# A decoder step with top-2-of-8 experts on one core: the gate tile's and the up tile's products are issued in turn

## The chip, the core and the metric

The kernel runs on one NeuronCore of a Trainium2 chip. TensorE multiplies matrices and adds its results to PSUM, which has eight banks of 2 KiB per partition (512 fp32 values); VectorE (DVE in the profile), ScalarE (ACT) and GpSimd (POOL) work on what it leaves; SyncE (SP) issues most transfers. Each engine runs its own instructions in order, and semaphores tie the engines together. The metric is the time of one execution on the device, in microseconds; lower is better.

## The reference, cut to what matters

One inference step of a two-layer decoder for 512 prompt tokens and 8 sample tokens, width 1024. The second layer ends in experts:

```python
def swiglu(h, wg, wu, wd):
    return (jax.nn.silu(h @ wg) * (h @ wu)) @ wd

def moe_ffn(h, w_router, b_router, wg, wu, wd):
    ...                                   # softmax over 8 experts, the best two of each token, gates sum to 1
    for e in range(N_EXPERTS):
        y = y + gates[..., e:e + 1] * swiglu(h, wg[e], wu[e], wd[e])
    return y
```

`wg[e]` and `wu[e]` are 1024 x 1408, `wd[e]` is 1408 x 1024, all fp32.

## The kernel before, in words

Tokens are sorted to experts, and the experts' work is cut into jobs of C = 192 token slots of one expert. This input gives eight jobs; `expert_pe(j)` holds TensorE's part of one. The first seven run in a hardware loop, the eighth behind it (`expert_pe(last, True)`).

Products are made to nearly fp32 precision from a fast fp32r format: each fp32 operand is split into a high part and a low part, and three of the four cross products are summed. For a job, `ejx[:, k, 0, :]` holds the high parts of 192 token columns for the k-th slice of 128 inputs, `ejx[:, k, 1, :]` the low parts, side by side. A weight slice of 128 x 128 has its high part in `ewh` and its low part in `ewl`.

A job is 18 units of weights. Units u = 0 to 10 (KE = 11) are gate and up: each makes one tile of 128 gate outputs (t = 0) and one of 128 up outputs (t = 1), summed over k = 0 to 7 (KD = 8). For each tile and each k there are two products into one PSUM bank:

- the high one (line 2888): weights `ewh`, moving operand all 384 columns of `ejx[:, k]`, added to columns 0 to 383 of the bank;
- the low one (line 2891): weights `ewl`, moving operand the 192 high columns, added to columns 192 to 383 of the same bank.

So 16 products make the gate tile, then 16 make the up tile: 32 in a unit, 352 in a job, 2816 in all. Each product is preceded by its own weight load (PEld in the profile), which TensorE runs beside earlier products. The k = 0 high product opens the bank (`start=True`).

The tiles use the four banks `EB = [0, 1, 6, 7]` in turn: unit u takes two, unit u + 1 the other two, unit u + 2 the first two again. `eb_wait(j, n)` makes TensorE wait until VectorE has read what the bank held before. The last product of a tile raises `eg_done`.

Behind it, for each unit: VectorE adds the two 192-column halves of the gate bank to `esg` and those of the up bank to `eup` (`tile_sum`, line 2184) and frees the banks by `eb_free`; ScalarE takes silu of `esg` (line 1400), VectorE multiplies (line 2242), ScalarE and GpSimd split the result into `ea` (lines 1406, 876, 878). The weights for later units are prepared three units round: ScalarE rounds `eraw` to `ewh` (`expert_hi`, line 1348) once the unit that used the slot before has raised `eg_done` for both of its tiles, and VectorE makes `ewl` (`expert_lo`, line 2148). In VectorE's order, unit u is: the multiply of u - 2, `expert_lo` of u + 2, the gate sum of u, the up sum of u. In unit 1 it also moves the result rows of the job before (lines 2172 to 2177).

Behind the products of unit 10, TensorE transposes the rows of the next job into the four banks in the order 6, 7, 0, 1 (`rows_in`, lines 2844 and 2849), each after `eb_wait`; in the last job it is `selection` (line 2869). Banks 0 and 1 are those of unit 10's gate and up tiles. Then come the 7 units of the down product (lines 2337 to 2339, 2914, 2915; 512 columns each).

Elsewhere, `tile` (line 2351) makes the dense layers' products with 260 columns, line 2337 to 2339 under `whi` those of the memory K/V with 256, line 2812 the rows of the first job with 192, line 2490 the convolution with 128.

## Time and profile before

| | us |
|---|---|
| median of 3 runs | 1776.14 |
| lowest, highest | 1775.26, 1777.95 |
| span of the profiled execution | 1771.1 |
| TensorE busy in it | 1662.0 |
| VectorE busy in it | 958.5 |
| ScalarE busy in it | 742.6 |
| GpSimd busy in it | 540.0 |

The profile is of one execution. Its span runs from the first to the last instruction; the time on the device holds some 5 us more around it. A product's row has the time at which TensorE took it up and a modelled end, so that neighbours overlap: how fast products really follow one another is read from the distance between their starts. The lines of the page and of the trace that the prediction rests on stand further down in numbered groups.

### The profile page before, as it was taken

To read this page: it belongs to the slowest core of one execution; us is meant where nothing else is said; L and a number is where in the kernel's file an instruction comes from. 1 tells how busy PE (TensorE), PEld (TensorE's weight loads), DVE (VectorE), ACT (ScalarE), POOL (GpSimd) and SP (SyncE) were. 2 spreads that over 40 slices of the span, in tenths; PEclk is the share of its full clock that TensorE was granted. 3 is DMA by queue.
4 is the path that set the end of the run, shared out by engine and by line. 5 is a ranking of instruction groups with operands and counts; after the bars stand their busy time and mean duration, and the time that the engine had idled before them with its cause. 6 is when DMAs were issued, how large, how long until landed. Compare 5 with 4: busy or idle time off the path is not lost.

```text
span 1771.1 us, 28804 instructions
## 1 busy us (share of the span) xinstructions
PE 1662.0 (94%) x11188; PEld 1509.4 (85%) x11188; DVE 958.5 (54%) x1176; ACT 742.6 (42%) x971; POOL 540.0 (30%) x333
## 2 busy tenths in 40 slices
PE   6898888999999998989899997999999999999998
PEld 5898678999999998989566585989898998989896
DVE  6796555211111013231585625868686776868686
ACT  6355454222222123221554224445454544545454
POOL 1001232455544443332000130633241523324172
PEclk9899889999999999999898998999999999999999
DMA  6624202344455342222533415889879697987971
GB/s 203 128 78 151 71 2 71 96 136 137 148 148 190 114 153 71 84 83 72 195 128 82 137 56 142 266 239 274 221 232 257 215 298 200 282 215 235 255 250 50
DMA packets 346266, 281.94 MB, mean 159 GB/s; under 512 B 9505, under 2 KB 311117, under 8 KB 346055
## 3 DMA queue, kind: packets, MB, share of 16 engines
q1 hardware_dynamic: 324947, 251.09, 48.6%
q10 hardware_dynamic: 18084, 18.14, 3.1%
q0 software_dynamic: 3168, 11.80, 2.2%
q8 instruction: 43, 0.70, 0.2%
q14 instruction: 24, 0.20, 0.0%
HBM read 246.62 MB, written 35.10 MB: 159 GB/s over the span
## 4 chain that ended last, share of the span: by engine, by line
PE 79%; DVE 10%; ACT 4%; issue 3%; POOL 2%; DMA 1%; SPq 1%; ACTq 0%; DVEq 0%; POOLq 0%
PE ps L2351 35%; PE ps L2888 14%; PE ps L2891 6%; PE ps L2337 3%; PE ps L2338 3%; PE ps L2339 3%; PE ps L2915 2%; PE ps L2914 2%; DVE cT L1629 2%; PE ps L2490 2%; DVE wlo L1506 1%; PE ps L2319 1%; PE ps L2665 1%; DVE zc L1970 1%; PE ps L2500 1%
## 5 line engine op out<-in xcount | busy, mean ns | idle before, releaser
L2888 PE MATMUL ps<-ejx,ewh 128*128 128x384 f32 x1408 | 403.0, 360 | 3.7 <-DVE ejx L2162 1.9
L2148 DVE TENSOR_TENSOR ewl<-eraw,ewh 128x2048 fp32r<-128x2048 f32 (+1 forms) x144 | 304.1, 2112 | 153.8 <-ACT ewh L1348 153.7
L1348 ACT ACTIVATE ewh<-eraw 128x2048 fp32r<-128x2048 f32 (+1 forms) x144 | 255.2, 1773 | 257.4 <-PE ps L2891 150.3
L2891 PE MATMUL ps<-ejx,ewl 128*128 128x192 f32 x1408 | 353.1, 251 | 0.0
L2351 PE MATMUL ps<-hh,whi 128*128 128x260 f32 x1504 | 312.2, 289 | 21.7 <-DVE hl L1870 16.5
L2351 PE MATMUL ps<-hl,whi 128*128 128x260 f32 x1504 | 307.9, 287 | 0.0
L2351 PE MATMUL ps<-hh,wlo 128*128 128x260 f32 x1504 | 307.8, 287 | 0.0
L876 POOL TENSOR_TENSOR ea<-eat,ea 128x128 fp32r<-128x128 f32 x88 | 171.7, 1951 | 340.2 <-ACT ea L1406 340.0
L2888 PEld LDWEIGHTS ps<-ejx,ewh 128*128 128x128 f32 x1408 | 265.2, 188 | 7.1 <-issue 7.1
L2891 PEld LDWEIGHTS ps<-ejx,ewl 128*128 128x128 f32 x1408 | 269.9, 192 | 0.0
L2351 PEld LDWEIGHTS ps<-hh,whi 128*128 128x128 f32 x1504 | 238.2, 193 | 24.8 <-issue 16.0
L2351 PEld LDWEIGHTS ps<-hl,whi 128*128 128x128 f32 x1504 | 237.2, 193 | 0.0
L2351 PEld LDWEIGHTS ps<-hh,wlo 128*128 128x128 f32 x1504 | 237.1, 193 | 0.0
L767 POOL TENSOR_TENSOR wlo<-raw,whi 128x2048 fp32r<-128x2048 f32 x36 | 166.0, 4611 | 110.7 <-ACT whi L1206 72.8
L1903 DVE TENSOR_TENSOR tmp<-ps,rstd 128x520 f32<-128x520 f32 x44 | 30.7, 700 | 198.7 <-PE ps L2351 194.9
L761 POOL TENSOR_TENSOR wlo<-raw,whi 128x2048 fp32r<-128x2048 f32 x13 | 59.6, 4582 | 175.7 <-ACT whi L938 175.7
L2351 PE MATMUL ps<-acth,whi 128*128 128x260 f32 x352 | 72.2, 287 | 4.1 <-POOL actl L808 4.1
L2351 PE MATMUL ps<-acth,wlo 128*128 128x260 f32 x352 | 71.7, 285 | 0.0
L2351 PE MATMUL ps<-actl,whi 128*128 128x260 f32 x352 | 71.6, 285 | 0.0
L808 POOL TENSOR_TENSOR actl<-tmp,acth 128x520 f32 (+1 forms) x22 | 29.2, 1328 | 138.1 <-ACT acth L1177 138.1
L2337 PE MATMUL ps<-ewh,ea 128*128 128x512 f32 x176 | 70.3, 399 | 0.0
L2915 PE MATMUL ps<-ewl,ea 128*64 128x512 f32 x176 | 70.0, 398 | 0.0
(438 smaller groups left out, 2571.9 us busy)
## 6 DMA issues: line engine op xcount, KB each, us to landing
eraw<-in_w_gate_e SPq DMA_DIRECT2D x88, 512.0 KB, 4.8
eraw<-in_w_up_e SPq DMA_DIRECT2D x88, 512.0 KB, 6.0
eraw<-in_w_down_e SPq DMA_DIRECT2D x64, 512.0 KB, 5.9
eraw<-in_w_down_e SPq DMA_DIRECT2D x48, 256.0 KB, 2.9
xs<-zero ACTq DMA_DIRECT2D x10, 1152.0 KB, 4.8
raw<-in_w_gate_d SPq DMA_DIRECT2D x22, 512.0 KB, 4.0
raw<-in_w_up_d SPq DMA_DIRECT2D x22, 512.0 KB, 5.2
raw<-in_w_down_d SPq DMA_DIRECT2D x16, 512.0 KB, 4.5
```

The costliest lines, as they stand in the source:

```text
L761: e.tensor_tensor(out=wlo[:, s, :], in0=raw[:, s, :], in1=whi[:, s, :].bitcast(F32), op=ALU.subtract).then_inc(w_lo, 1)
L767: e.tensor_tensor(out=wlo[:, s, :], in0=raw[:, s, :], in1=whi[:, s, :].bitcast(F32), op=ALU.subtract).then_inc(w_lo, 1)
L876: e.tensor_tensor(out=ea[:, m, C + CB:2 * C], in0=eat[:, m % 2, 0:P], in1=ea[:, m, 0:P].bitcast(F32), op=ALU.subtract)
L1348: e.activation(ewh[:, s, 0:n], eraw[:, u % RAW, 0:n], ACT.Copy).then_inc(ew_hi, 1)
L2148: e.tensor_tensor(ewl[:, s, 0:n], eraw[:, u % RAW, 0:n], ewh[:, s, 0:n].bitcast(F32), ALU.subtract)\
L2337: e.matmul(dst, w_hi_, x_hi, start=first, stop=False, skip_group_check=check)
L2338: e.matmul(dst, w_hi_, x_lo, start=False, stop=False, skip_group_check=check)
L2339: return e.matmul(dst, w_lo_, x_hi, start=False, stop=last, skip_group_check=check)
L2351: ins = e.matmul(ps[:, 2 * q + h, 0:HALF], w, xx[:, k, h * HALF:(h + 1) * HALF], start=opens, stop=closes)
L2888: e.matmul(ps[:, q, 0:2 * C], ewh[:, s, o:o + P], ejx[:, k, :, :].rearrange("p h n -> p (h n)"), start=(k == 0), stop=(k == KD - 1), skip_ ...
L2891: ins = e.matmul(ps[:, q, C:2 * C], ewl[:, s, o:o + P], ejx[:, k, 0, :], start=False, stop=(k == KD - 1), skip_group_check=True)
L2915: ins = e.matmul(ps[0:CB, 2 + c, :], ea[:, k, P:C], wlm, start=False, stop=(k == KE - 1), skip_group_check=True)
```

## The change

In a gate/up unit TensorE waits for both banks at the start, and then issues the 32 products in another order. In a first pass over k, the gate tile's high product alternates with the up tile's low product; in a second pass, the gate tile's low product alternates with the up tile's high one. The up bank is now opened by its low product (`start=True` on 192 columns), and its first high product finds columns 0 to 191 unwritten. Both tiles end in the last two products, which raise `eg_done` once each. Nothing else differs: the same products with the same operands, the same number of waits, the same work on the other engines.

```diff
-                        for t in range(2):
-                            eb_wait(j, 2 * u + t)
-                            q = EB[eb_at(2 * u + t)[0]]
-                            for k in range(KD):
-
-                                o = k * 2 * P + t * P
-                                e.matmul(ps[:, q, 0:2 * C], ewh[:, s, o:o + P],
-                                         ejx[:, k, :, :].rearrange("p h n -> p (h n)"), start=(k == 0),
-                                         stop=(k == KD - 1), skip_group_check=True)
-                                ins = e.matmul(ps[:, q, C:2 * C], ewl[:, s, o:o + P], ejx[:, k, 0, :], start=False,
-                                               stop=(k == KD - 1), skip_group_check=True)
-                            ins.then_inc(eg_done, 1)
+                        eb_wait(j, 2 * u)
+                        eb_wait(j, 2 * u + 1)
+                        gq, uq = EB[eb_at(2 * u)[0]], EB[eb_at(2 * u + 1)[0]]
+
+                        def high(q, k, t, first, last_):
+                            o = k * 2 * P + t * P
+                            return e.matmul(ps[:, q, 0:2 * C], ewh[:, s, o:o + P],
+                                            ejx[:, k, :, :].rearrange("p h n -> p (h n)"), start=first, stop=last_,
+                                            skip_group_check=True)
+
+                        def low(q, k, t, first, last_):
+                            o = k * 2 * P + t * P
+                            return e.matmul(ps[:, q, C:2 * C], ewl[:, s, o:o + P], ejx[:, k, 0, :], start=first,
+                                            stop=last_, skip_group_check=True)
+
+                        for k in range(KD):
+                            high(gq, k, 0, k == 0, False)
+                            low(uq, k, 1, k == 0, False)
+                        for k in range(KD):
+                            gate_done = low(gq, k, 0, False, k == KD - 1)
+                            up_done = high(uq, k, 1, False, k == KD - 1)
+                        gate_done.then_inc(eg_done, 1)
+                        up_done.then_inc(eg_done, 1)
```

## Rows read from the trace of the kernel before

**Rows 1.** The page: the span, and TensorE's busy time, share and instructions.
```profile
span 1771.1 us, 28804 instructions
PE 1662.0 (94%) x11188; PEld 1509.4 (85%) x11188; DVE 958.5 (54%) x1176; ACT 742.6 (42%) x971; POOL 540.0 (30%) x333
```
**Rows 2.** The page: the chain that ended last, by line.
```profile
PE ps L2351 35%; PE ps L2888 14%; PE ps L2891 6%; PE ps L2337 3%; PE ps L2338 3%; PE ps L2339 3%; PE ps L2915 2%; PE ps L2914 2%; DVE cT L1629 2%; PE ps L2490 2%; DVE wlo L1506 1%; PE ps L2319 1%; PE ps L2665 1%; DVE zc L1970 1%; PE ps L2500 1%
```
**Rows 3.** The page's groups: count | busy us, mean ns | idle before, releaser.
```profile
L2888 PE MATMUL ps<-ejx,ewh 128*128 128x384 f32 x1408 | 403.0, 360 | 3.7 <-DVE ejx L2162 1.9
L2891 PE MATMUL ps<-ejx,ewl 128*128 128x192 f32 x1408 | 353.1, 251 | 0.0
```
**Rows 4.** Windows: stretch, us busy (instructions), clock share, DMA share, GB/s; TensorE.
```profile
1200.00:1240.00 40.00, 40.00 (x283) 1.00 0.95 274
```
**Rows 5.** Timeline inside unit 0 of the second job: start us, duration us, engine.
```profile
1200.10 0.25 PE L2891 MATMUL ps<-ejx,ewl 128*128 128x192 f32 x1
1200.11 0.19 PEld L2888 LDWEIGHTS ps<-ejx,ewh 128*128 128x128 f32 x1
1200.19 0.36 PE L2888 MATMUL ps<-ejx,ewh 128*128 128x384 f32 x1
1200.21 0.19 PEld L2891 LDWEIGHTS ps<-ejx,ewl 128*128 128x128 f32 x1
1200.39 0.25 PE L2891 MATMUL ps<-ejx,ewl 128*128 128x192 f32 x1
1200.39 0.19 PEld L2888 LDWEIGHTS ps<-ejx,ewh 128*128 128x128 f32 x1
```
**Rows 6.** Timeline: 128-column products (x16) and 192-column products (x8), each run merged.
```profile
182.73 1.95 PE L2490 MATMUL ps<-ushift,wring 128*128 128x128 f32 x16
1107.74 1.06 PE L2812 MATMUL ps<-oh,hth 128*128 128x192 f32 x8
```
**Rows 7.** Timeline: 256 columns, one bank, first and last of eleven; 260 columns, two banks.
```profile
29.74 0.28 PE L2338 MATMUL ps<-wlo,hmh 128*128 128x256 f32 x1
...
30.94 0.28 PE L2339 MATMUL ps<-whi,hml 128*128 128x256 f32 x1
...
100.26 0.40 PE L2351 MATMUL ps<-hh,whi 128*128 128x260 f32 x2
```
**Rows 8.** Timeline, 512 columns: three in a bank, a bank change, then two banks alternating.
```profile
1745.58 0.39 PE L2337 MATMUL ps<-ewh,ea 128*128 128x512 f32 x1
...
1746.04 0.39 PE L2339 MATMUL ps<-ewh,ea 128*128 128x512 f32 x1
1746.26 0.39 PE L2914 MATMUL ps<-ewh,ea 128*128 128x512 f32 x1
...
1749.94 0.62 PE L2932 MATMUL ps<-flo,eye 128*128 128x512 f32 x2
```
**Rows 9.** Timeline of VectorE: a unit's two sums, in unit 0 and in unit 10.
```profile
1203.24 0.56 DVE L2184 TENSOR_REDUCE eup<-ps 128x192 f32<-128x384 f32 x1 [0.36 <-PE ps L2891]
...
1248.35 0.55 DVE L2184 TENSOR_REDUCE esg<-ps 128x192 f32<-128x384 f32 x1
1248.82 0.55 DVE L2184 TENSOR_REDUCE eup<-ps 128x192 f32<-128x384 f32 x1
```
**Rows 10.** Timeline of TensorE at the end of that unit 10, and the next rows' transposes.
```profile
1248.46 0.25 PE L2891 MATMUL ps<-ejx,ewl 128*128 128x192 f32 x1
1248.55 1.31 PE L2844 MATMUL ps<-ident,gtok 128*128 128x128 f32 x8
...
1249.42 0.20 PEld L2844 LDWEIGHTS ps<-ident,gtok 128*128 128x128 f32 x2 [0.26 <-DVE eup L2184]
```
**Rows 11.** Timeline: unit 2's up sum, unit 4's first product, the last job's wait.
```profile
1215.11 0.54 DVE L2184 TENSOR_REDUCE eup<-ps 128x192 f32<-128x384 f32 x1
...
1216.69 0.36 PE L2888 MATMUL ps<-ejx,ewh 128*128 128x384 f32 x1
...
1717.72 0.55 PE L2869 MATMUL ps<-ident,ohd 128*128 128x128 f32 x3 [2.13 <-DVE esg L2184]
```

## The prediction, made before the changed kernel was run

> **What bounds the kernel now.** I read the page's busy times first: TensorE has work in 94% of the span [rows 1]. The chain that ended last then says where it counts: 20% of the span lies on lines 2888 and 2891, the products that the change reorders [rows 2]. Their groups show 1408 of each and almost no idle time before them, 3.7 and 0.0 us [rows 3]. A window inside a job shows TensorE busy for all of 40.00 us at a granted clock of 1.00, which is the 2.4 GHz level [rows 4]. So in the gate and up units nothing but the rate at which products follow one another sets the time, and the question is what sets that rate. Busy times can't say (they overlap); starts can. From one low product to the next, 1200.10 to 1200.39, a pair takes 0.285 us (ten such pairs give the third digit; 1408 of them make 401 us, which is the 403.0 busy of line 2888) [rows 3, 5].
>
> **Why a pair takes 0.285 us.** A column's price comes from two sizes. The eleven 256-column products start 0.120 apart ((30.94 - 29.74) / 10) [rows 7]. From 1745.58 to 1746.04 the 512-column ones take 0.46 for two, and over the three steps to 1746.26 0.227 each [rows 8]. That is 0.107 us for 256 columns, 0.418 ns a column, and some 0.013 us per product beside the columns. A 384-column product should then keep TensorE for 0.120 + 128 x 0.000418 = 0.173 us. Small products don't go by that: 128-column ones start (1.95 - 0.275) / 15 = 0.112 apart, 192-column ones (1.06 - 0.27) / 7 = 0.113 [rows 6], though 192 columns at 0.418 ns are only 0.080. Both wait for the same thing, their weights: within a pair the load for the low product starts 0.10 to 0.11 after the load for the high one [rows 5], so a load keeps the loader that long. A product that follows a 192-column one thus finds its weights only 0.112 after that one began. The pair is 0.173 + 0.112 = 0.285 us, which is what is measured. Nothing is left over for a bank.
>
> The start distances alone would mislead here: low to high is 0.09 and high to low 0.20 [rows 5], as if the low product stood 0.04 behind the high one whose bank it shares. But the high product is recorded at 1200.19, while its weights, whose load began at 1200.11, need until 1200.22. Its length shows it too: 0.28 for 256 columns and 0.39 for 512 give 0.335 for 384, and it is 0.36, some 0.025 more; the low one's 0.25 is not lengthened [rows 5, 7, 8].
>
> **The same for banks alone.** Three 256-column products into one bank: 0.120 apart. The 260-column ones alternate between two banks: two recorded as 0.40 with 0.28 for one, 0.12 apart, four columns (0.002) more [rows 7]. At 512 columns the step that changes banks (1746.04 to 1746.26) is 0.22, those within a bank 0.23, and the alternating pair (0.62 - 0.39) 0.23 [rows 8]. The 128-column products add to the very same columns nine times in a row at 0.112 [rows 6].
>
> **Part one, the order of the products.** Per unit still 16 high and 16 low, each with its own load. By the sums above a product's cost hangs on its own columns and on how long the next load is covered: 16 x 0.173 + 16 x 0.112 = 4.56 us a unit before and after. In the middle of a unit two low products now meet and at its end two high ones; after a low one it is 0.112 and after a high one 0.173 whatever comes next, so this is nothing either. I take 0 us. What the trace doesn't show is two products of unequal width meeting in different banks; bounds from the nearest rows: if all that a high product seems to hold back its low neighbour went, beyond the usual 0.013, a pair would lose 0.025 us, 1408 x 0.025 = 35 us; if a change of bank cost what 0.62 - 0.39 = 0.23 has over 0.227, 0.003 x 2816 = 8.4 us. I take the value between, zero, as the 0.285 comes out without either.
>
> The Trainium skill, "TensorE: Matmul & The Clock Gate", section "Back-to-back issue gap", gives columns / 2.4 ns plus 2.5 ns for a product alone at full clock: 0.1625 + 0.0825 = 0.245 us for a pair. An estimate from that page would leave 0.040 us a pair unexplained, 56 us in 1408, for something like the bank to hold. The trace disagrees with it already where no small product takes part, with 0.227 at 512 columns against the page's 0.216.
>
> **Part two, both tiles end together.** The gate tile's last product moves from the middle of the unit to the place before the last. VectorE's gate sum waits for it; behind that wait stand, in VectorE's queue, the up sum, the multiply and the next `expert_lo`, and for these wait ScalarE's silu and TensorE's bank and weight waits. In before the gate sum used little of its head start, since `expert_lo` stood ahead of it: it began at 1248.35, and the unit's last product ended at 1248.46 + 0.25 = 1248.71 [rows 9, 10]. Now it can't begin before the last low product has ended, which is 0.09 + 0.36 - 0.25 = 0.20 before the unit's end [rows 5], plus 0.04 until VectorE starts (1203.24 after an end at 1203.20) [rows 9]: 1248.55, or 0.20 later; the up sum follows 0.47 behind as before, 0.20 later too. Within a job this is hidden. In steady units VectorE then waits over 1 us for ScalarE anyway. The tightest place is unit 2, where result rows delay the sums: the up sum ends at 1215.65 and unit 4 needs the bank at 1216.69 [rows 11], 1.04 us, of which 0.2 goes. Moving the up bank's wait to the unit's start costs nothing for the same reason; it would begin to cost if VectorE came 0.8 us later still.
>
> At a job's end it is on the path. The transposes into banks 0 and 1 wait for exactly these two sums: the fourth pair already stands 0.26 us for the up sum, whose end (1249.37) is followed by the load at 1249.42 [rows 9, 10]. With the up sum 0.20 later this pair, and all behind it, comes 0.20 later. Seven jobs: 7 x 0.20 = 1.4 us. In the last job VectorE is 2 us behind, and TensorE waits 2.13 us for it [rows 11]; the 0.2 that VectorE picks up in unit 1 may stay: 0 to 0.2. Together +1.5 us.
>
> The Trainium skill, "Perfetto Trace Analysis", section "Matmuls", says that independent groups should rotate through banks so that reading one out overlaps the next group's products. That speaks against this change, which ends two groups at once. Were the gate sum wholly pushed behind the up sum's old start, 0.47 us a job, it would cost eight times 0.47, 3.8 us; the trace bears out 0.20.
>
> **Sum.** 1771.1 + 0 + 1.5 = 1772.6 us of span; the median lies 5.0 above the profiled span, and 1776.14 + 1.5 = 1777.6.
>
> **Rivals.** (A) The bank does hold the low product back. For it: high to low is 0.20 where 384 columns take 0.16, and no row has a 384-column product followed by another into part of its columns. Against it: the load rows, and 0.173 + 0.112. It would give 1776.1 - 35 + 1.5 = 1743; if only a part of it is real, anything from 1743 up to 1772. Chance 0.14. (By the 56 us estimated from that page of the Trainium skill it would be 1722.) (B) A change of bank has a price of its own. For it: the alternating 512-column pair at 0.23 against 0.227; against it: 260 and 256 columns. It would add up to 8.4 us at 0.003 us a product, 1786, and decides from 0.0007 us a product on, where 2816 of them and the 1.5 us pass 3.6 us. Chance 0.10. (C) VectorE's later sums cost more at the job's end, for instance because the third pair of transposes waits for the gate sum and the fourth again for the up sum: 8 x 0.47 = 3.8 us, 1780. Chance 0.06. (D) The order does nothing at all, not even at the job's end: 1776. This lies within my own case.
>
> **How the numbers follow.** A difference of 0.2%, 3.6 us, is about what a measurement of this kernel can tell from no change. My case and D have 0.70, from 1773 to 1779.7. Faster: A, 0.14, less its smallest part. Slower: B and C, 0.16. The range leaves out A, and takes in B and C nearly whole: 1772.6 to 1785.5. Faster 0.14, same 0.70, slower 0.16.
>
> **What would show it.** Right: in a window inside a job low-to-low and high-to-high starts stay 0.285 us apart, a unit 4.55; the gate sum starts 0.2 later against the unit's end; the wait ahead of the transposes is longer by some 0.2 each job. Wrong by A: pairs at 0.26 or less and high to low near 0.17 while low to high stays. Wrong by B: pairs at 0.287 and more. If the clock share in the jobs fell below 1.00, all of this would be off.

## The result, and the profile after

The changed kernel takes 1781.13 us, the median of nine runs (1778.15 to 1783.78), beside 1776.14 us for the kernel before, the median of nine (1772.69 to 1779.49). The ratio is 1.0027 with a 95% interval of 1.0018 to 1.0037: slower by 3.2 to 6.6 us. The forecast was +1.5 us, to be seen as no change (a difference under 0.2%, 3.6 us), in a range from 1772.6 to 1785.5. The time lies inside the range, but the change is slower by more than that 0.2%.

The page of the changed kernel, with its span and TensorE's share (it answers to [rows 1]), and then the groups of the high and the low products, which answer to [rows 3] (count | busy us, mean ns | idle before):

```profile
span 1779.3 us, 28884 instructions
PE 1669.8 (94%) x11188; PEld 1515.4 (85%) x11188; DVE 963.3 (54%) x1176; ACT 743.2 (42%) x971; POOL 540.9 (30%) x333
```

```profile
L2888 PE MATMUL ps<-ejx,ewh 128*128 128x384 f32 x1408 | 404.4, 361 | 4.4 <-issue 2.4 <-DVE ejx L2162 2.0
L2894 PE MATMUL ps<-ejx,ewl 128*128 128x192 f32 x1408 | 341.4, 253 | 0.0
```

Both kernels have 11188 products. What differs on the page is small, and it can mislead: the high line's busy time grew by 1.4 us, and the low line's fell by 11.7 us, while the kernel became slower. Rows of pipelined products overlap, and starts must be read instead. The one difference that is not in the times is the number of instruction rows, 80 more: the change calls for as many waits as before, but they take more rows. This comes back below. The chain that ended last has the shares of [rows 2] for the products that lead it, 14% and 6% for the two changed lines. A window of 40 us within a job has a granted clock of 1.00 as before, to be read beside [rows 4] (stretch, busy, busy and count of TensorE, clock, DMA share, GB/s):

```profile
1208.00:1248.00 40.00, 40.00 (x281) 1.00 0.90 266
```

**A yardstick that chance touches less.** The profiled spans differ by 8.2 us (1771.1 and 1779.3), but part of that is chance. The view of one line's instructions gives their first and last start: count, shortest, median and longest ns, then the stretch. First before, then before once more (from the eighth run below), then after:

```profile
L2888 PE MATMUL ps<-ejx,ewh x1408: 358/358/660, 1119.2 to 1714.5; 128*128 128x384 f32 x176
```

```profile
L2888 PE MATMUL ps<-ejx,ewh x1408: 358/358/443, 1121.1 to 1716.4; 128*128 128x384 f32 x176
```

```profile
L2888 PE MATMUL ps<-ejx,ewh x1408: 333/361/657, 1123.1 to 1724.6; 128*128 128x384 f32 x176
```

The experts' first product came at 1119.2 and 1121.1 in two executions of the very same kernel, and between 1117.2 and 1124.9 in all kernels run here, though nothing ahead of it was touched: that is chance, about 4 us either way. From the first to the last high product, however, both executions of before took 595.3 us. Up to the last product, high or low, it is 595.6 us in both (595.58 and 595.57 by the trace's starts, which it holds to the nanosecond) and 601.4 after: +5.9 us, all in the part that was changed. The rest of the 8.2 is 4.0 ahead of the experts, less 1.7 behind them.

The first job is still open to chance. In the first execution of before its unit 0 took 6.06 us, since TensorE's granted clock was at its lower level there for a part of it (a mean of 0.74); in the second that unit took 4.61, and TensorE stood 1.19 us at the start of unit 6 for a sum of VectorE. That the two first jobs agree (79.27 and 79.22 us) is a coincidence. The changed kernel is like the first execution of before in this (6.12 us, a mean clock of 0.74), so the two can be compared.

**Where the 5.9 us are.** By first products a job of the middle takes 77.72 us before (1276.15 to 1353.85 and its like) and 78.49 after. The 0.77 is made of three terms.

First, the pace inside a unit. It was 4.551 us before and is 4.593 to 4.600 now, in every unit but the first of a job. The timeline of the changed kernel's unit 3 in the third job has a first pass (high gate, low up), a meeting of two low products in the middle, and a second pass (low gate, high up); a row with x2 is two neighbours merged (start us, duration us, engine):

```profile
1295.78 0.36 PE L2888 MATMUL ps<-ejx,ewh 128*128 128x384 f32 x1
...
1297.49 0.36 PE L2888 MATMUL ps<-ejx,ewh 128*128 128x384 f32 x1
1297.68 0.36 PE L2894 MATMUL ps<-ejx,ewl 128*128 128x192 f32 x2
1297.88 0.36 PE L2888 MATMUL ps<-ejx,ewh 128*128 128x384 f32 x1
...
1299.62 0.37 PE L2888 MATMUL ps<-ejx,ewh 128*128 128x384 f32 x1
1299.91 0.54 PE L2888 MATMUL ps<-ejx,ewh 128*128 128x384 f32 x2
```

From 1295.78 to 1297.49 lie six pairs of the first pass: 1.71 us, 0.285 each, the old pace, although every product goes to another bank than its neighbour. Then two low products (the x2 of 1297.68), and from 1297.88 to 1299.62 again six pairs: 1.74 us, 0.290 each. The two high products that meet at 1299.91 and the next unit's first pass are at the old pace again. So half of the pairs cost 0.0055 us more: 8 x 0.0055 = 0.044 a unit, nearly 0.5 a job of 11 units. From a job's first gate product to the first transpose behind its units it is 50.12 before and 50.61 after; over the eight jobs this makes 3.9 us.

Second, the end of a job. After, TensorE's transposes of the next job's rows, the two sums they wait for, and the first down product behind them (to be read beside [rows 9, 10]):

```profile
1253.78 0.56 DVE L2184 TENSOR_REDUCE esg<-ps 128x192 f32<-128x384 f32 x1 [0.15 <-PE ps L2894]
1253.78 1.51 PE L2844 MATMUL ps<-ident,gtok 128*128 128x128 f32 x8
1254.25 0.55 DVE L2184 TENSOR_REDUCE eup<-ps 128x192 f32<-128x384 f32 x1
1254.39 0.20 PEld L2844 LDWEIGHTS ps<-ident,gtok 128*128 128x128 f32 x2 [0.25 <-DVE esg L2184]
1254.86 0.20 PEld L2844 LDWEIGHTS ps<-ident,gtok 128*128 128x128 f32 x2 [0.26 <-DVE eup L2184]
1255.87 0.50 PE L2337 MATMUL ps<-ewh,ea 128*128 128x512 f32 x1
```

And the same point before, whose transposes began at 1248.55 [rows 10]:

```profile
1250.43 0.50 PE L2337 MATMUL ps<-ewh,ea 128*128 128x512 f32 x1
```

From the first transpose to the first down product it was 1250.43 - 1248.55 = 1.88, and is 1255.87 - 1253.78 = 2.09 (2.08 by the third digit). That is the +0.20 that was forecast. Its form is nearly the forecast one: the gate sum now waits for the low product, and the transposes wait twice. The added wait (0.25) stands ahead of the third pair, for the gate sum; the fourth pair's wait for the up sum is as long as before (0.26), only later.

Third, something that the prediction has no term for. Between a job's last down product and the next job's first gate product (the turn, from here on), before:

```profile
1275.52 0.40 PE L2915 MATMUL ps<-ewl,ea 128*64 128x512 f32 x1
1276.15 0.41 PE L2888 MATMUL ps<-ejx,ewh 128*128 128x384 f32 x1 [0.24 <-issue]
```

and after:

```profile
1280.92 0.40 PE L2926 MATMUL ps<-ewl,ea 128*64 128x512 f32 x1
1281.66 0.41 PE L2888 MATMUL ps<-ejx,ewh 128*128 128x384 f32 x1 [0.35 <-issue]
```

0.638 us became 0.744 (0.63 and 0.74 in the rows), and the idle time named "issue" grew from 0.24 to 0.35: TensorE waited for its own sequencer. The seven turns of before lie between 0.637 and 0.695, those of after all at 0.744 to 0.745, so that the seven together cost 0.6 us more.

Together: 3.9 for the pace, 7 x 0.20 = 1.4 for the jobs' ends and 0.6 for the turns make 5.9 us, which is what was measured (the down products between them take the same to 0.1). The open questions are what makes the second pass slower, whether the change of banks has a part in it, and what the 0.106 is.

### The profile page after: what moved, and what is told of

It reads as the page before. It is cut to its first block, busy times and chain, and to the rows that moved or that the text cites. A ratio compares the mean times of both kernels' runs of the same rounds, so it can differ in the third digit from the quotient of the medians.

```text
span 1779.3 us, 28884 instructions
## 1 busy us (share of the span) xinstructions
PE 1669.8 (94%) x11188; PEld 1515.4 (85%) x11188; DVE 963.3 (54%) x1176; ACT 743.2 (42%) x971; POOL 540.9 (30%) x333
## 4 chain that ended last, share of the span: by engine, by line
PE 79%; DVE 11%; ACT 4%; issue 3%; DMA 1%; SPq 1%; POOL 1%; ACTq 0%; DVEq 0%; POOLq 0%
PE ps L2351 35%; PE ps L2888 14%; PE ps L2894 6%; PE ps L2337 3%; PE ps L2338 3%; PE ps L2339 3%; PE ps L2926 2%; PE ps L2925 2%; DVE cT L1629 2%; PE ps L2490 2%; DVE wlo L1506 1%; PE ps L2319 1%; PE ps L2665 1%; PE ps L2812 1%; PE ps L2716 1%
## 5 line engine op out<-in xcount | busy, mean ns | idle before, releaser
L2894 PE MATMUL ps<-ejx,ewl 128*128 128x192 f32 x1408 | 341.4, 253 | 0.0
L2888 PEld LDWEIGHTS ps<-ejx,ewh 128*128 128x128 f32 x1408 | 259.4, 189 | 7.8 <-issue 7.8
```

The source lines that it names most:

```text
L2888: return e.matmul(ps[:, q, 0:2 * C], ewh[:, s, o:o + P], ejx[:, k, :, :].rearrange("p h n -> p (h n)"), start=first, stop=last_, skip_grou ...
L2894: return e.matmul(ps[:, q, C:2 * C], ewl[:, s, o:o + P], ejx[:, k, 0, :], start=first, stop=last_, skip_group_check=True)
```

## The experiments

Each kernel's stretch from the experts' first to their last gate or up product is a better measure than its time, since it leaves out the chance ahead of the experts. All of them in one table, the stretches by starts to the nanosecond; "unit" is a steady unit of the middle jobs. Of the twelve runs only the first and the eleventh were timed more than once, and they have a ratio below; the other times are of one execution each and say little by themselves:

| kernel | stretch, us | against 595.6 | unit, us | time, us |
|---|---|---|---|---|
| before / before again | 595.6 / 595.6 | 0 | 4.551 | 1776.14 / 1776.27 |
| after | 601.4 | +5.9 | 4.593 to 4.600 | 1781.13 |
| second pass high first | 597.9 | +2.4 | 4.553 | 1780.01 |
| low first, one bank | 603.5 | +7.9 | 4.640 | 1778.41 |
| waits and ends alone | 600.4 | +4.8 | 4.551, two jobs 4.640 | 1782.90 |
| the same again | 599.9 | +4.3 | 4.551 | 1779.67 |
| low reads the next slice | 595.6 | 0.0 | 4.551 | 1770.90 |
| two lows meet, one bank | 599.3 | +3.7 | 4.593 to 4.600 | 1777.14 |
| one wait fewer | 595.7 | +0.1 | 4.551 | 1776.34 |
| eight highs, eight lows | 598.3 | +2.7 | 4.587 | 1777.59 |
| one meeting a job | 595.7 | +0.1 | 4.550 to 4.553 | 1775.71 |
| transposes reordered | 595.6 | +0.1 | 4.551 | 1775.07 |
| other meeting moved | 598.9 | +3.4 | 4.593 or 4.547 | 1778.83 |

**1. The second pass with the high product first.** Banks alternate in both passes, and the waits and the ends are those of the change. The two lows no longer meet in the middle of a unit; they meet one product before its end (gate lows 6 and 7), right ahead of the two highs that meet there. The edit is against the changed kernel:

```diff
                         for k in range(KD):
+                            if k < KD - 1:
+                                high(uq, k, 1, False, False)
                             gate_done = low(gq, k, 0, False, k == KD - 1)
-                            up_done = high(uq, k, 1, False, k == KD - 1)
+                        up_done = high(uq, KD - 1, 1, False, True)
```

> The changed kernel, with the second pass issued as high (up tile) then low (gate tile) of the same slice k, but for the last slice, where the low one comes first so that both tiles still end in the last two products. In the trace of the changed kernel the first pass keeps the old pace (0.2845 us a pair) and only the second is slow (0.290), a unit 4.594 instead of 4.551. Theory S (slices): a pair costs some 5.5 ns more when the product that follows a high one takes its moving operand and weights from the next slice k instead of the same one. It expects the pair in the second pass back at 0.2845 and a unit at 4.55 to 4.56, so 8 x 11 x 0.04 = 3.6 us less than the changed kernel. Theory B (banks): it is slow because in the second pass the high products add to the bank that was opened by low ones and the low ones to columns that high ones have written in the other pass; the order within a slice changes nothing, a unit stays at 4.59. Both expect the job's end and the loop's turn as in the changed kernel (+0.20 and +0.10 us a job).

Measured: 1780.01 us against 1777.19, ratio 1.0013 (1.0004 to 1.0023). Its timeline in the third job: the two high products that meet at a unit's end, then the next unit's end, with the two lows that meet just ahead of its highs:

```profile
1291.67 0.54 PE L2888 MATMUL ps<-ejx,ewh 128*128 128x384 f32 x2
...
1296.03 0.36 PE L2894 MATMUL ps<-ejx,ewl 128*128 128x192 f32 x2
1296.23 0.53 PE L2888 MATMUL ps<-ejx,ewh 128*128 128x384 f32 x2
```

4.56 a unit (4.553 by the third digit). The job's end (2.08) and the turn (0.744) are those of after, and a job takes 78.04. So products that alternate between two banks all through a unit run at the pace of before; the pace was lost to the order in which wide and narrow products meet. The lows do meet here too, but the highs meet right behind them, and there are no alternating pairs between the two meetings in which a slower pace could show. What is left, +2.4 us of stretch, is near the 1.4 + 0.6 = 2.0 us of the other two terms.

**2. The low product first, in one bank.** The kernel before with each pair turned round; no bank alternates within a tile, and no two equal products meet anywhere in a job.

```diff
-                                e.matmul(ps[:, q, 0:2 * C], ewh[:, s, o:o + P],
-                                         ejx[:, k, :, :].rearrange("p h n -> p (h n)"), start=(k == 0),
+                                e.matmul(ps[:, q, C:2 * C], ewl[:, s, o:o + P], ejx[:, k, 0, :], start=(k == 0),
                                          stop=(k == KD - 1), skip_group_check=True)
-                                ins = e.matmul(ps[:, q, C:2 * C], ewl[:, s, o:o + P], ejx[:, k, 0, :], start=False,
+                                ins = e.matmul(ps[:, q, 0:2 * C], ewh[:, s, o:o + P],
+                                               ejx[:, k, :, :].rearrange("p h n -> p (h n)"), start=False,
```

> The kernel before, tile by tile in one bank each, with the two products of a slice in the other order: low (which now opens the bank), then high. No two banks alternate. Theory S: every high product is now followed by the low one of the next slice, so all 16 pairs of a unit pay 5.5 ns, a unit 4.55 + 0.09 = 4.64 us. Theory B: a unit stays at 4.55, since each tile stays in its bank. The job's end and the loop's turn stay as before in both.

The timeline, with the first low product of two neighbouring units, in the first job and in the third:

```profile
1134.19 0.25 PE L2888 MATMUL ps<-ejx,ewl 128*128 128x192 f32 x1
1138.74 0.25 PE L2888 MATMUL ps<-ejx,ewl 128*128 128x192 f32 x1
...
1290.85 0.25 PE L2888 MATMUL ps<-ejx,ewl 128*128 128x192 f32 x1
1295.49 0.25 PE L2888 MATMUL ps<-ejx,ewl 128*128 128x192 f32 x1
```

4.55 in the first job, 4.64 in the third and in all the others: 16 pairs at 0.2845 or 16 at 0.290. One kernel, the same instructions, two paces, and each lasts through a whole job. Products of 384 and 192 columns in turn thus have two self-keeping rhythms, and something at a job's start picks one. Of the +7.9 us in the table 1.5 are not the pace's: the first unit of the first job took 7.62 us, with a mean granted clock of 0.58 over it, where before's had 0.74 and took 6.06.

**3. Waits and ends of the change, products as before.** Both bank waits at the unit's start; both signals at its end, the first on the last high product.

```diff
+                        eb_wait(j, 2 * u)
+                        eb_wait(j, 2 * u + 1)
                         for t in range(2):
-                            eb_wait(j, 2 * u + t)
...
-                                e.matmul(ps[:, q, 0:2 * C], ewh[:, s, o:o + P],
+                                hi_ = e.matmul(ps[:, q, 0:2 * C], ewh[:, s, o:o + P],
...
-                            ins.then_inc(eg_done, 1)
+                        hi_.then_inc(eg_done, 1)
+                        ins.then_inc(eg_done, 1)
```

> The kernel before with its order of products, but with the change's waits and ends: both banks are waited for at the unit's start, and both rises of eg_done stand on the last two products. My theory of the job's end: the unit stays at 4.551, the stretch from the last gate/up product to the first down product is 0.2 us longer a job, as in the changed kernel (1.88 to 2.08). A rival, that this wait comes from the other order of products (a high product ahead of the transposes), expects 1.88. The turn of the loop (0.64 before, 0.75 after) is open: if it hangs on where the waits stand it is 0.75, if on the order or the placing of the code it may stay at 0.64.

Its page counts 28884 instruction rows, as the change's does. The timeline: the first high products of two neighbouring units in the first job, the same in the third, and a job's end:

```profile
1140.33 0.36 PE L2889 MATMUL ps<-ejx,ewh 128*128 128x384 f32 x1
1144.97 0.36 PE L2889 MATMUL ps<-ejx,ewh 128*128 128x384 f32 x1
...
1297.36 0.36 PE L2889 MATMUL ps<-ejx,ewh 128*128 128x384 f32 x1
1301.91 0.36 PE L2889 MATMUL ps<-ejx,ewh 128*128 128x384 f32 x1
...
1333.77 1.63 PE L2844 MATMUL ps<-ident,gtok 128*128 128x128 f32 x8
1333.88 0.56 DVE L2184 TENSOR_REDUCE esg<-ps 128x192 f32<-128x384 f32 x1 [0.22 <-PE ps L2889]
...
1335.96 0.50 PE L2337 MATMUL ps<-ewh,ea 128*128 128x512 f32 x1
```

Three readings. The turn is 0.743 here too (0.743 to 0.790 over the seven), with the products of before: the 0.106 belongs to where the waits stand, not to the products. The first transpose to the first down product takes 2.19, which is 0.1 more than was expected of it: the gate's signal sits on the last high product here, which ends 0.09 before the unit does, where in the change it sits on a low one that ends 0.20 before. Against the first transpose the gate sum begins 0.20 earlier before, at the same time in the change and 0.11 later here, and the price is 0, 0.20 and 0.31: it follows the time at which the first sum can begin, which is what the forecast's step says. And the first and the last job ran at 4.64 a unit, the six between at 4.551, in the very order of before. That was not expected by anything.

**4. The low product reads another slice.** Both products of a pair read the same slice of `ejx`, before and in the change. Here the low product reads the next slice (the low part of the sums is then over wrong pairs of slices).

```diff
-                                ins = e.matmul(ps[:, q, C:2 * C], ewl[:, s, o:o + P], ejx[:, k, 0, :], start=False,
+                                ins = e.matmul(ps[:, q, C:2 * C], ewl[:, s, o:o + P], ejx[:, (k + 1) % KD, 0, :], start=False,
```

> The kernel before, where the low product of slice k takes the moving operand of slice k + 1 (of 8, round): its weights, order and banks are as before. The result of the experts is not the reference's: their low part is summed over the wrong pairs. Theory S splits: if the cost lies in the moving operand's slice, each pair's low product now reads another slice than the high one ahead of it, and the next high one the same, so a unit is 4.64 us; if it lies in the order of the weight loads, 4.55. Theory B expects 4.55.

Measured: 4.551 a unit in every job (unit 3 of the third job starts at 1287.84 and unit 4 at 1292.39), and a stretch of 595.6: which slice is read has no part in it.

**5. Two lows meet, in one bank.** The gate tile goes low 7, high 0, low 0, ... low 6, high 7, and the up tile as before: two lows meet at the gate tile's start, two highs between the tiles, and banks alternate nowhere.

```diff
...
+                            if t == 0:
+                                low(KD - 1, True)
+                                for k in range(KD - 1):
+                                    high(k)
+                                    low(k)
+                                ins = high(KD - 1, last_=True)
+                            else:
+                                for k in range(KD):
+                                    high(k, k == 0)
+                                    ins = low(k, last_=(k == KD - 1))
```

> The first four runs felled theory S: in the run with only the waits and ends changed, jobs 0 and 7 ran at 0.290 us a pair (4.64 a unit) and jobs 1 to 6 at 0.2845 (4.55) with one and the same order; with low first, job 0 ran at 4.55 and jobs 1 to 7 at 4.64. New theory P (pace): a chain of high and low products has two paces, 0.2845 and 0.290 us a pair, keeps the one it is in, and takes the slow one after two low products in a row and the fast one after two high ones. This kernel has no alternating banks and keeps high then low of the same slice; in each gate tile the low product of slice 7 is issued first (opening the bank), right behind a low one, and the high one of slice 7 last, right ahead of the up tile's first high one. P expects the gate tile slow and the up tile fast, a unit 4.59, as in the changed kernel. S (slices) and B (banks) both expect 4.55.

The two lows that meet at a unit's start, the two highs in its middle, the next unit's lows:

```profile
1291.80 0.36 PE L2893 MATMUL ps<-ejx,ewl 128*128 128x192 f32 x2
...
1294.03 0.54 PE L2887 MATMUL ps<-ejx,ewh 128*128 128x384 f32 x2
...
1296.40 0.36 PE L2893 MATMUL ps<-ejx,ewl 128*128 128x192 f32 x2
```

The gate tile takes 2.343 us and the up tile 2.250 (2.344 and 2.256 in most other units), 4.593 to 4.600 together: the change's unit to the third digit, with no alternation of banks. Together with the first run this settles the question of the banks from both sides: alternation all through a unit costs nothing where no meeting of lows stands ahead of a chain of pairs, and such a meeting without alternation costs all of the pace that the change lost.

**6. One wait fewer.** Before, without the bank waits of unit 0 (the four waits ahead of it cover those banks).

```diff
-                            eb_wait(j, 2 * u + t)
+                            if u > 0:
+                                eb_wait(j, 2 * u + t)
```

> The kernel before without the bank waits of unit 0 inside the tiles, which repeat two of the four waits just ahead of them. The turn of the loop, from the last down product to the next job's first product, was 0.64 us before and 0.74 to 0.75 in all three kernels that have one wait more ahead of unit 0's first product. If a wait there costs 0.1 us, the turn is now 0.53 us; if the 0.1 came from the placing of the code, it stays near 0.64. The pace inside the units: 4.55 under all theories, unless the start of a job can set it.

Its timeline at the turn into the third job:

```profile
1278.91 0.40 PE L2916 MATMUL ps<-ewl,ea 128*64 128x512 f32 x1
1279.55 0.41 PE L2889 MATMUL ps<-ejx,ewh 128*128 128x384 f32 x1 [0.24 <-issue]
```

The turn stayed at 0.638: a miss. The page still counts 28804 instruction rows, as for before, so no row went away with the two waits. The packed trace shows why. It holds the rows of TensorE's sequencer too, which the timeline leaves out, and a wait row can hold two waits: the row that lost one of the dropped waits stayed for its other one. Between the last down product and the first gate product there are five sequencer rows before and in this kernel, and six in the change and in the third run. The sixth is a wait row, and the row behind it starts 0.106 us after it. TensorE has 135 wait rows before and 215 in the change, which are the 80 rows more. So the 0.106 us is one more wait row, taken while nothing is queued ahead of it. The run that was to take a row away didn't, so this rests on the rows themselves and on the kernels with the sixth row (0.743 and more) and without it (0.637 to 0.695).

**7. Eight highs, then eight lows**, in one bank and into the same columns, to measure the two terms of the pair by themselves.

```diff
...
+                            for k in range(KD):
+                                high(k, k == 0)
+                            for k in range(KD):
+                                ins = low(k, last_=(k == KD - 1))
```

> The kernel before with each tile's eight high products first and then its eight low ones, in its one bank. It measures the two terms of the prediction by themselves: a product that follows a high one is put at 0.173 us, one that follows a low one at 0.112 (weights). Then a unit is 16 x 0.173 + 16 x 0.112 = 4.56 us, as before. If the two products of a pair cost each other something that a row of equals doesn't pay, it is less: with 0.109 after a low one (as transposes show) 4.51. If one bank or the same columns again at once had a price (theory B, or the rival of the prediction that a bank holds a product back), the low ones would stand further apart than 0.113 or the high ones further than 0.173.

Its timeline in one tile: seven of the highs merged, the eight lows, and the next tile's first high:

```profile
1293.01 1.38 PE L2887 MATMUL ps<-ejx,ewh 128*128 128x384 f32 x7
1294.23 1.03 PE L2893 MATMUL ps<-ejx,ewl 128*128 128x192 f32 x8
1295.10 0.36 PE L2887 MATMUL ps<-ejx,ewh 128*128 128x384 f32 x1
```

High to high is 0.1733 steadily, low to low 0.109 to 0.117 with a mean of 0.111. Both terms of the sum, 0.173 and 0.112, are right for products among their equals, and eight products that add to the same columns at that rate leave nothing for a bank. But the terms don't simply add up: a unit takes 4.587 us and not the expected 4.56. Where a tile's highs follow the lows of the tile before, the first highs start 0.201, 0.176 and 0.182 apart before 0.1733 is reached; the second low comes 0.088 after the first and gives back a part of it.

**8. Before again**, to see what one kernel's two executions differ by.

> The kernel before, unchanged, profiled a second time. Theory P: the pace of a job is set where it starts and then kept. If the start's timing sets it by chance, some jobs may now stand at 4.64 a unit; if the code sets it, all eight jobs stand at 4.55 again. The stretch ahead of the experts, which the change doesn't touch, ended at 1119.2 in the first profile and between 1117.2 and 1124.9 in the others; this run says how much of that is chance.

Its stretch is the second of the three rows on the yardstick: 595.3 for the high products both times, with a start that is 1.9 us later, and all jobs at 4.55. The first job reached the same length in another way, as said there.

**9. One meeting a job.** Unit 0 is high-low, the others are low-high: two lows meet once in a job.

```diff
+                                for part in ((0, 1) if u == 0 else (1, 0)):
+                                    opens = k == 0 and part == (0 if u == 0 else 1)
...
```

> The kernel before, each tile in its one bank; unit 0 of a job is issued high then low as before, units 1 to 10 low then high. So each job has one meeting of two low products, between units 0 and 1, and none of two high ones. Theory P: that meeting sets the slow pace and nothing sets it back, so units 1 to 10 of all eight jobs take 4.64 us, in job 0 too, where the run with low first from the start kept 4.55. If instead the pace of a job were set where the job starts (the loop's turn, or code outside the loop), job 0 would stay at 4.55. In unit 0 the old pace, 4.55 to 4.60.

Its timeline at the start of unit 1, where the lows meet, and at the start of unit 2, in the third job:

```profile
1283.49 0.36 PE L2895 MATMUL ps<-ejx,ewl 128*128 128x192 f32 x2
...
1288.15 0.25 PE L2895 MATMUL ps<-ejx,ewl 128*128 128x192 f32 x1
```

The lows meet at 1283.49, and unit 2 starts 4.57 after the second of them, which began at 1283.578: the meeting's own unit takes 4.574, the later ones 4.550 to 4.553. The old pace survived the meeting. A theory by which a meeting of two lows always brings the slower pace is refuted.

**10. The third kernel once more.**

> The kernel with only the waits and ends changed, a second time. It ran jobs 0 and 7 slow (4.64) and jobs 1 to 6 fast (4.55). If the pace a job starts with is set by its code and its first wait, the same jobs are slow again; if it is chance, others may be, or none. The stretch from the last gate/up product to the first down product again 2.19 to 2.20 us.

Measured: all eight jobs at 4.551, the first (unit 3 from 1136.45 to 1141.01) and the last too. The slower pace of two jobs in the third run was chance. The wait at the job's end (2.19 to 2.20) and the turn (0.743) were the same again. The stretch is 4.3 longer than before's, of which 7 x 0.31 for the jobs' ends and 0.6 for the turns, 2.8 together, are theirs; the other 1.5 lies in the first job (1119.77 to 1200.93, 81.2 us beside 79.3 before), and there in unit 0, which took 7.58 us beside 6.06. The windows over that unit, here and then before (stretch, busy, busy and count of TensorE, clock, DMA share, GB/s), show why:

```profile
1119.70:1127.40 7.70, 7.63 (x33) 0.58 0.77 204
```

```profile
1119.10:1125.20 6.10, 6.04 (x32) 0.74 0.87 232
```

The granted clock has two levels, full and half (2.4 and 1.2 GHz). A mean of 0.58 over 7.70 us is 6.5 us at the half level, 0.74 over 6.10 is 3.2: the 3.3 us more at half speed cost some 1.6. This is the clock and not the kernel.

**11. Transposes reordered**, on the kernel before: the small transposes of tiles 0 and 1 ahead of the large ones of tiles 2 and 3, to fill the wait of 0.26 us [rows 10].

```diff
-                for c in range(4):
-                    q = EB[eb_at(2 * KE + c)[0]]
-                    eb_wait(j, 2 * KE + c)
+                for pair_ in ((0, 1), (2, 3)):
+                    for c in pair_:
+                        q = EB[eb_at(2 * KE + c)[0]]
+                        eb_wait(j, 2 * KE + c)
...
-                for c in range(4):
+                    for c in pair_:
```

> A version meant to beat the kernel before: its expert units unchanged; in the next rows' transposes the small ones of the first two banks are issued ahead of the large ones of the last two, so that the 0.26 us in which TensorE waited for the up sum is filled with the small ones (four at 0.062). The stretch from the last gate/up product to the first down product should go from 1.88 to about 1.66 us, 7 x 0.2 = 1.5 us in all, 0.08%: to be seen in the trace, hardly in the times. All units at 4.55. A rival: the wait ends with the sum and not with TensorE's queue, so nothing is filled and it stays at 1.88.

Its timeline at a job's end, from the first transposes (four large, then four small) to the first down product:

```profile
1326.94 0.60 PE L2845 MATMUL ps<-ident,gtok 128*128 128x128 f32 x4
1327.47 0.46 PE L2850 MATMUL ps<-ident,gtok 64*128 64x64 f32 x4
...
1328.84 0.50 PE L2337 MATMUL ps<-ewh,ea 128*128 128x512 f32 x1
```

1775.07 us against 1777.87, ratio 0.9993 (0.998 to 1.0006): no difference that shows. The wait is filled, but the stretch to the down product is 1328.84 - 1326.94 = 1.90, beside 1.88 before. The small transposes of this kernel start 0.062 us apart and the large ones 0.108, but the first small one starts 0.20 after the last large one, and the next large one 0.15 after the last small one. Either change of tile size thus costs about 0.1 us beyond the usual step, and the two added ones eat what the filled wait gave.

**12. The meeting of the highs moved.** As in the fifth kernel, but the two highs meet one pair before the gate tile's end. The edit is against the fifth kernel:

```diff
-                                for k in range(KD - 1):
+                                for k in range(KD - 2):
                                     high(k)
                                     low(k)
-                                ins = high(KD - 1, last_=True)
+                                high(KD - 2)
+                                high(KD - 1)
+                                ins = low(KD - 2, last_=True)
```

> The meeting of two low products was followed by the slow pace in the changed kernel and in the run with the kick (8 pairs after a meeting of two high ones), and not in the run with one kick a job (16 pairs or more after a job's start, no meeting of high ones). So the meeting alone doesn't decide. This kernel is the one with the kick (one bank a tile, no alternation), with the meeting of two high products one pair earlier: nine pairs then lie between it and the meeting of two low ones, and six and a half behind that. Theory T (timing): a disturbance throws the chain into the one pace or the other by the point of the chain's rhythm at which it falls; one pair more may change the outcome, and a unit would be 4.55 to 4.56. Rival M (memory): it takes an earlier meeting of high ones, at whatever distance; then the stretch is slow as before, 6.5 x 5.5 ns, a unit 4.58 to 4.60.

The lows that meet at a unit's start, the up tile's first high product, and the next unit's lows; first in unit 3 of the third job, then in unit 6 of the fourth:

```profile
1293.67 0.36 PE L2893 MATMUL ps<-ejx,ewl 128*128 128x192 f32 x2
1296.04 0.36 PE L2887 MATMUL ps<-ejx,ewh 128*128 128x384 f32 x1
1298.27 0.36 PE L2893 MATMUL ps<-ejx,ewl 128*128 128x192 f32 x2
...
1385.52 0.36 PE L2893 MATMUL ps<-ejx,ewl 128*128 128x192 f32 x2
1387.92 0.36 PE L2887 MATMUL ps<-ejx,ewh 128*128 128x384 f32 x1
1390.11 0.36 PE L2893 MATMUL ps<-ejx,ewl 128*128 128x192 f32 x2
```

From the lows to the high it is 2.37 in the one unit and 2.40 in the other, and from there to the next lows 2.23 and 2.19: by the third digit the gate tile is fast (2.277) and the up tile slow (2.317) in the first, and the reverse (2.320 and 2.273) in the second. Over all 88 units the lows' meeting was followed by the slower pace in 50 and by the old one in 38, the highs' by the slower in 33 and by the old one in 55. It doesn't change from unit to unit at random: behind the first two or three units of a job all others are alike, slow behind the lows in five jobs and slow behind the highs in three. The first theory's unit of 4.55 to 4.56 was missed (4.593 in nearly all), and the rival's 4.58 to 4.60 was met, but not in the place that it named, since in three jobs the slow part is the up tile. So neither kind of meeting carries the pace with it. What decides is not in the order of the products alone; that it is the point of the rhythm at which the meeting falls fits all of this, but no run here controls that point.

## Why the prediction was right or wrong

**What bounds the kernel, and the price of a pair: right.** The rate of the products sets the time [rows 3, 4], and the two terms, 0.173 for a high and 0.112 for a low product, were measured by themselves in the seventh run (0.1733 and 0.111). The meeting of two highs in the changed kernel is 0.174. That the terms add up whatever the order is the part that failed, as follows.

**Part one, the order of the products, "I take 0 us": wrong, by 3.9 us of the 5.9.** The step that failed is "after a low one it is 0.112 and after a high one 0.173 whatever comes next, so this is nothing either". It holds for the meetings themselves (two lows at 0.11, two highs at 0.17), and it held for the first pass. It fails for what follows a meeting: the chain of wide and narrow products in turn has two rhythms that keep themselves up, 0.2845 and 0.290 us a pair, and the meeting of two lows in the middle of the change's units was followed by the slower one in 87 of 88, and that of two highs by the faster (the exception to each is the very first unit, where the clock was low for a part). In the trace the faster one repeats every three pairs (0.8535 us) and the slower one every two (0.580). The kernel before stood in the faster one throughout in both its profiles, so that its trace had one pace to show, and the sum of 0.173 and 0.112 met it. Nothing in [rows 5 to 8] could have shown the other; a bound of a few ns a pair around a figure read from a single rhythm would have covered it.

**Rival A, the bank holds the low product back: refuted.** The first pass alternates banks and is as fast as before; eight products in one bank are no slower. The recorded starts of 0.09 and 0.20 were, as the prediction put it, no price. The estimate from the Trainium skill, "TensorE: Matmul & The Clock Gate", section "Back-to-back issue gap" (0.245 us a pair, 56 us to be had), went with it: the faster of the two paces is 0.2845. The page gives that formula for a product alone, and says itself that it leaves out the weight loads in a stream of small products.

**Rival B, a change of bank costs: refuted as a mechanism, near in size.** It was to be seen by "pairs at 0.287 and more", and half of the pairs are at 0.290; but the first run has every change of bank and 4.553 a unit, and the fifth has none within a tile and 4.593 to 4.600. The 0.003 us over 0.227 that the alternating 512-column products have [rows 8] is there by the digits too (0.226 to 0.236 us from start to start, 0.2305 in the mean of six), but the pairs of the first run don't have it; what makes it there isn't shown. Whoever had stopped at the trace of after would have called this rival right.

**Part two, the end of a job: right.** +0.20 a job, in the place and by the signals that were named. The third kernel bears the step out by its miss: its gate sum may start 0.1 later still, and the down product comes 0.1 later. Both waits of rival C are there (0.25 and 0.26), but the second was there before, and the transposes come later only by what the sums do: the price is 0.20 and not its 0.47. The 0 to 0.2 us that the last job was to add can't be read: from the first transpose to the first down product it takes 7.5 and 8.5 us in two executions of before and 6.4 after. Within a job the later sums cost nothing: in the third kernel, which has them, a steady unit is 4.551.

**"Moving the up bank's wait to the unit's start costs nothing": wrong at one place.** It costs nothing within a job, as forecast, and 0.6 us over the seven turns, through one more wait row that TensorE's sequencer takes while the engine is empty. The prediction weighed when the wait would be met, and not what the wait itself takes where nothing runs ahead of it.

**The sum's anchor.** "The median lies 5.0 above the profiled span" mixed two things: the profiled run of the change took 1781.07 us with a span of 1779.3, 1.8 around it, and the second profile of before took 1776.27 with 1774.5, again 1.8. So the other 3 us must have been an execution of before that was shorter than its median; its own time is not on record. It did no harm, since the difference was added to the median.

So of +5.9 us in the stretch, 1.4 were forecast, 0.6 are the turn and 3.9 the pace; by the medians the change came out 5.0 us slower where 1.5 was said. That the time still lies in the range of 1772.6 to 1785.5 is luck as far as the mechanism goes: its upper part was there for rivals B and C, and neither is what happened. The prediction's own sign of being right, a unit of 4.55, was not seen.

**Left open.** What the two rhythms are in the chip, and what exactly picks one: the runs show that meetings of equal products can switch it and banks don't, not by what mechanism. A version that beats both kernels was not found: the first kernel is better than the change, but not than before, and the eleventh is level with before.

## What to carry to other kernels

A change of order among products of unequal size can cost some 0.6% of their stretch (3.9 us of 595.6) without any row saying so: compare starts over six pairs on both sides of each place where two equal products meet, and don't take a pace read from one kernel as the only one. Test a suspected cause (here the banks) with two kernels, one that has it without the side effect and one that has the side effect without it, and look in the trace whether the edit removed what it was to remove; the trace of the change alone pointed to the wrong one. Moving a wait ahead of work is free only where the engine still has work queued; at an empty engine count about 0.1 us for each added row.

## What the runs showed of the hardware that was not expected

Two self-keeping paces of one and the same instruction stream (384- and 192-column products in turn, each with its own weights): 0.2845 and 0.290 us a pair, 4.551 and 4.640 a unit, in different jobs of one execution (second run) and in different executions of one kernel (third and tenth).

The start of the experts, with nothing changed ahead of it, lay anywhere between 1117.2 and 1124.9 us in the executions of these kernels, while the 595.6 us behind it repeat to 0.1 in two executions of before and in four variants that keep its pace, its rows of waits and its ends (the fourth, sixth, ninth and eleventh run). For a change inside such a stretch, the stretch in one profile says more than a median of whole runs, once its first job is looked at: there the granted clock alone moved it by 1.5 us in the second and the tenth run.

TensorE's change between 128- and 64-row tiles puts 0.15 to 0.20 us between two starts, about 0.1 us beyond the usual step (eleventh run); two such changes cost as much as the filled wait gave.

A wait row ahead of work costs nothing while products are queued (a steady unit of 4.551 in the third run) and 0.106 us at a turn, where the engine is empty.
